# A hybrid RG-LRU and pooling encoder step: the sample tile in groups of four channels, and another end of the last block

**Profiler page.** The page is one execution under the profiler, slowest core; times in us unless marked ns, Lnnn a source line. Parts: engine busy times, 40 slices in busy tenths (PEclk is TensorE's granted clock), DMA queues, the critical chain, the costliest instruction groups (busy, mean ns, idle before and its releaser), DMA issues.

```text
span 974.3 us, 17207 instructions; the slowest of 8 cores (968.8 to 974.3 us)
## 1 busy us (share of the span) xinstructions
PE 950.8 (98%) x4773; PEld 449.2 (46%) x4773; DVE 786.6 (81%) x1223; ACT 773.7 (79%) x1296; POOL 282.0 (29%) x558
## 2 busy tenths in 40 slices
PE   7999999999999999999999999999999999999996
PEld 5544444444444444444444444444444445455553
DVE  4768979786796969869787897878679698887967
ACT  3799797877978678787696969777697969988764
POOL 3422315113242314312212142322226043211222
PEclk8999999999999999999999999999999999999998
DMA  9999959978955549747785476736756356767633
GB/s 227 166 209 256 217 123 178 187 221 258 263 162 141 186 137 261 211 115 213 218 186 175 143 222 209 215 134 177 222 145 201 98 170 213 218 209 237 192 89 114
DMA packets 111072, 183.13 MB, mean 188 GB/s; under 512 B 65281, under 2 KB 69889, under 8 KB 110978
## 3 DMA queue, kind: packets, MB, share of 16 engines
q1 hardware_dynamic: 100608, 162.81, 54.5%
q0 software_dynamic: 10224, 18.94, 13.3%
q10 hardware_dynamic: 146, 0.27, 0.1%
HBM read 157.13 MB, written 29.12 MB: 191 GB/s over the span
## 4 chain that ended last, share of the span: by engine, by line
PE 83%; ACT 6%; issue 5%; DMA 3%; DVE 2%; POOL 0%; SPq 0%; ACTq 0%; DVEq 0%; POOLq 0%
PE psum L933 55%; PE psum L1302 11%; PE psum L1336 10%; PE psum L1343 2%; DMA xb<-xp 2%; DMA wi<-w_rg 1%; PE psum L1020 1%; PE psum L1017 1%; PE psum L1183 1%; ACT wk L1058 1%; ACT wk L1041 1%; ACT wk L1187 0%; ACT L1187 0%; ACT u2t L1314 0%; DVE wk L997 0%
## 5 line engine op out<-in xcount | busy, mean ns | idle before, releaser
L933 PE MATMUL psum<-ut,ring 128*128 128x512 bf16 x2496 | 563.8, 380 | 0.0
L933 PEld LDWEIGHTS psum<-ut,ring 128*128 128x128 bf16 x2496 | 243.6, 98 | 292.4 <-issue 3.5
L997 DVE SCALAR_TENSOR_TENSOR wk<-xw,cvec,wk 128x512 f32<-128x512 f32 x171 | 124.5, 746 | 23.9 <-ACT wk L985 18.8
L1336 PE MATMUL psum<-wpg,u2t 128*128 128x512 bf16 x512 | 119.1, 379 | 1.9 <-ACT wpg L1404 1.5
L1302 PE MATMUL psum<-wout,mg 128*128 128x512 bf16 x512 | 116.7, 379 | 1.1 <-DVE wk L1067 0.7
L834 POOL TENSOR_SCALAR stat<-stat 128x1 f32<-128x1 f32 x98 | 41.8, 428 | 248.4 <-ACT wk L1356 98.8
L933 PE MATMUL psum<-ut,wpg 128*128 128x512 bf16 (+1 forms) x368 | 76.1, 359 | 5.9 <-ACT ut L887 5.8
L1336 PEld LDWEIGHTS psum<-wpg,u2t 128*128 128x128 bf16 x512 | 49.7, 98 | 62.3 <-issue 3.2
L836 POOL TENSOR_TENSOR stat<-stat,negh 128x1 f32<-128x1 f32 x98 | 74.5, 761 | 9.9 <-POOL stat L834 0.4
L1302 PEld LDWEIGHTS psum<-wout,mg 128*128 128x128 bf16 x512 | 49.5, 98 | 60.2 <-issue 2.5
L1082 POOL COPY hst<-wk 128x1 f32<-128x1 f32 x46 | 36.2, 795 | 89.6 <-DVE wk L1077 87.4
(11 more groups left out here) (208 smaller groups left out, 1548.6 us busy)
## 6 DMA issues: line engine op xcount, KB each, us to landing
ring<-win_bf SPq DMA_DIRECT2D x150, 512.0 KB, 4.8
xb<-xp SPq DMA_DIRECT2D x64, 512.0 KB, 7.0
yp<-xb SPq DMA_DIRECT2D x31, 512.0 KB, 3.5
ring<-w_in POOLq DMA_DIRECT2D x16, 512.0 KB, 12.1
win_bf<-ring SPq DMA_DIRECT2D x16, 512.0 KB, 9.1
wpg<-w_in POOLq DMA_DIRECT2D x10, 512.0 KB, 11.4
xb<-w_ple_gate SPq DMA_DIRECT2D x8, 512.0 KB, 6.6
win_bf<-wpg SPq DMA_DIRECT2D x6, 512.0 KB, 16.6
```

What stands on the lines that cost most here:

```text
L933: nd("pe", pe_cost(8, N // cuts), [lambda e, kc=kc, a=a, z=z: e.matmul(b.ap[:, a:z], lhsT=s.ap.rearrange("p (k n) -> p k n", k=8)[:, kc, o ...
L997: nd("dve", dve_cost(N), lambda e, j=j, w=w: e.scalar_tensor_tensor(out=av(), in0=xw()[:, :, 3 - j:W - j], scalar=w, in1=av(), op0=ALU.mul ...
L1336: nd("pe", pe_cost(8, 512), [lambda e, hf=hf, kc=kc, eb=eb, u2t=u2t: e.matmul(eb[hf].ap, lhsT=u2t.ap.rearrange("p (k n) -> p k n", k=8)[:, ...
```

**Starting point.**

| what | value |
|---|---|
| median of 3 runs | 976.49 us (973.47 to 979.55) |
| the profiled execution | 975.85 us |
| its span, slowest core (2) | 974.3 us |
| its shortest core (5) | 968.8 us |
| PE busy | 950.8 us, 98% |
| DVE busy | 786.6 us, 81% |
| ACT busy | 773.7 us, 79% |
| POOL busy | 282.0 us, 29% |

**Computes.**

```python
def mixer_layer(x, p, ...):
    u = rmsnorm(x, norm_mix)
    xl, gl, xp, gp, ml, mp = split(u @ w_in)          # 8, 8, 4, 8, 8, 8 blocks of 128 channels
    xc, new_conv = causal_conv(xl, conv_s, conv_w, conv_b)          # width 4
    r = sigmoid(block_diag(xc, w_a) + b_a); i = sigmoid(block_diag(xc, w_i) + b_i)
    a = exp(-8 * r * softplus(-lam)); b = sqrt(1 - a * a) * i * xc
    h = scan(h = a * h + b)                                          # along time
    pool_out = (w_pool @ (trailing mean of 2/4/8/16 frames - frame) + b_pool) * pool_scale * silu(gp)
    merged = sigmoid(ml) * h * silu(gl) + sigmoid(mp) * pool_out
    x = x + merged @ w_out
    x = x + sigmoid(rmsnorm(x, norm_ple) @ w_ple_gate) * (p @ w_ple)
y = rmsnorm(x, final_norm)
```

**Change tried.**

1. `phase_b` of the sample tile becomes `phase_b_rows`. The eight channel blocks are done in two groups of four. Four projections of 128 columns go into the four quarters of one PSUM bank (`quad`, L1259), so that one instruction can work on 512 columns. Silu, tanh of the merge gates, the copy to `xcb`, square, square root and the products are one instruction for four channel blocks (L1281, L1284, L1286, L1321, L1324, L1339, L1342, L1357, L1370, L1372, L1376, L1389, L1393). Ops with a scale or bias for each channel stay at 128 columns (L1316, L1330, L1354, L1363, L1290), and the scans at 32 (L1381, 16 for a group). Buffers come from `wk`, now with four parts that are tracked apart; `ws` has 4 instead of 14.
2. `last_block` has five parts, of 256, 256, 256, 128 and 128 columns (L1414, L1418). Its sum of squares comes from three Squares (L1435). 1/sqrt is a Sqrt on ACT (L1442) and a reciprocal on DVE (L1445) instead of a pow on POOL; a Sqrt of one column whose value isn't used (L1430) stands ahead of the Squares behind the last tanh. Half 2 of the final scale is one instruction (L1453).
3. The final scale (L1539) of tile 8's block and of tile 7's blocks 1 and 2 is cut in two halves; those of block 2 come behind the last block's last DVE op (`ends`).
4. `ORDER` has other entries for tiles 6, 7 and 8 and for the loads of the sample states (`ss`).

Elsewhere lines only move: L933 is L943 now, L1067 L1077, L1091 L1101, L1187 L1197, L1190 L1200, L1302 L1478, L1307 L1483, L1336 L1511, L1343 L1518, L1350 L1525, L1356 L1531, L1363 L1544.

```diff
-           a1=-14793.788, host=7, sc=0.5, slag=24170.975, hb=2, lb=2, ws=14, sl=2966.681, sy=1594.855, sw=2176.42,
+           a1=-14793.788, host=7, sc=0.5, slag=24170.975, hb=2, lb=2, ws=4, sl=2966.681, sy=1594.855, sw=2176.42,
...
-         "sq8.1": 26944, "ss": -75383, "w0.0": 16814, "w0.1": -23453, "w0.2": -14853, "w0.3": -9982, "w0.4": -25940,
+         "sq8.1": -36343, "ss": -44722, "w0.0": 16814, "w0.1": -23453, "w0.2": -14853, "w0.3": -9982, "w0.4": -25940,
...
+    def whole(self, vals):
+        out = []
+        for v in vals:
+            if isinstance(v, tuple):
+                out.append(v)
+            else:
+                out += [(v, i) for i in range(4 if v.pool == "wk" else 1)]
+        return out
...
-    mkpool("xb", 6, [128, 1024], F32, nsub=2)
+    mkpool("xb", 6, [128, 1024], F32, nsub=3)
...
-    mkpool("wk", 20, [128, 512], F32, reserve=PRM["rw"])
-    mkpool("ws", PRM["ws"], [128, 128], F32, reserve=3)
+    mkpool("wk", 20, [128, 512], F32, nsub=4, reserve=PRM["rw"])
+    mkpool("ws", PRM["ws"], [128, 128], F32)
...
+    def phase_b_rows(S):
...
+        def quad(m0, holds, tag):
+            Z.tag = tag
+            b = Z.val("fb")
+            for k in range(4):
+                m = m0 + k
+                s = w_slot(S["pass"], m // 2, at(m))
+                nd("pe", pe_cost(8, 128), [lambda e, kc=kc, s=s, b=b, k=k, o=(m % 2) * 128: e.matmul(
+                    b.ap[:, cut(k)], lhsT=s.ap.rearrange("p (k n) -> p k n", k=8)[:, kc, o:o + 128], rhs=ut_v()[:, kc, :],
+                    start=(kc == 0), stop=(kc == 7)) for kc in range(8)], reads=[s, (UT, 0), (UT, 4)], writes=[b],
+                   nom=at(m), holds=holds if k == 0 else ())
+            return b
...
+            b_gp = quad(20 + c0, [tg], t_gp)
+            b_mp = quad(36 + c0, [tm], t_mp)
...
+            nd("act", act_cost(512), lambda e, tg=tg, b_gp=b_gp: e.activation(out=tg.ap, in_=b_gp.ap, func=AF.Silu),
+               reads=[b_gp], writes=[tg], nom=n_gp, tset=T_SILU)
...
+                nd("act", act_cost(128, ptrs=2), lambda e, k=k, acc=acc, b_xl=b_xl, c=c0 + k: e.activation(
+                    out=acc.ap[:, cut(k)], in_=b_xl.ap[:, cut(k)], func=AF.Identity,
+                    scale=CV.ap[:, CW + 24 + c:CW + 24 + c + 1], bias=CV.ap[:, CB + c:CB + c + 1]),
+                   reads=[b_xl, CV], writes=[(acc, k)], nom=n_xl)
...
+            for j in (1, 2, 3):
+                for k in range(4):
+                    col = CW + (3 - j) * 8 + c0 + k
+                    nd("dve", dve_cost(128), lambda e, j=j, k=k, col=col, acc=acc, xw4=xw4: e.scalar_tensor_tensor(
+                        out=seg3(acc.ap[:, cut(k)], 4), in0=xw4(k // 2)[:, k % 2, :, 3 - j:L + 3 - j],
+                        scalar=CV.ap[:, col:col + 1], in1=seg3(acc.ap[:, cut(k)], 4), op0=ALU.mult, op1=ALU.add),
+                       reads=[X[k // 2], (X[k // 2], 1), (acc, k), CV], writes=[(acc, k)], nom=n_xl)
...
+            tanhs = []
+            for w_v, W_, dst, hb_ in ((wa_v, WA, aa, HBA), (wi_v, WI, ti, HBI)):
+                b = Z.val("fb")
+                nd("pe", pe_cost(4, 128), [lambda e, k=k, b=b, w_v=w_v, xcb=xcb, c=c0 + k: e.matmul(
+                    b.ap[:, cut(k)], lhsT=w_v[:, c, :], rhs=xcb.ap[:, cut(k)], start=True, stop=True) for k in range(4)],
+                   reads=[xcb, W_], writes=[b], nom=n_ml, holds=[dst])
+                for k in range(4):
+                    tanhs.append(nd("act", act_cost(128, ptrs=1), lambda e, k=k, b=b, dst=dst, o=hb_ + c0 + k: e.activation(
+                        out=dst.ap[:, cut(k)], in_=b.ap[:, cut(k)], func=AF.Tanh, scale=0.5, bias=CV2.ap[:, o:o + 1]),
+                                    reads=[b, CV2], writes=[(dst, k)], nom=n_ml + 500, tset=T_TANH))
+            nd("dve", dve_cost(512), lambda e, ti=ti, acc=acc: e.scalar_tensor_tensor(
+                out=ti.ap, in0=ti.ap, scalar=1.0, in1=acc.ap, op0=ALU.add, op1=ALU.mult),
+               reads=[ti, acc], writes=[ti], nom=n_ml + 1000)
+            Z.tag = "ex%d.%d" % (i_, q)
+            exps = []
+            for k in range(4):
+                n = nd("act", act_cost(128, False, ptrs=2), lambda e, k=k, aa=aa, o=HCL + c0 + k: e.activation(
+                    out=aa.ap[:, cut(k)], in_=aa.ap[:, cut(k)], func=AF.Exp, scale=CV2.ap[:, o:o + 1],
+                    bias=CV2.ap[:, o:o + 1]), reads=[(aa, k), CV2], writes=[(aa, k)], nom=n_ml + 1000, tset=T_EXP)
+                Z.after(n, *tanhs)
+                exps.append(n)
+            a2 = Z.val("wk")
+            Z.tag = "sq%d.%d" % (i_, q)
+            nd("act", act_cost(512, False), lambda e, aa=aa, a2=a2: e.activation(out=a2.ap, in_=aa.ap, func=AF.Square),
+               reads=[aa], writes=[a2], nom=n_ml + 1010)
+            nd("act", act_cost(512, False), lambda e, a2=a2: e.activation(
+                out=a2.ap, in_=a2.ap, func=AF.Sqrt, scale=-0.25, bias=0.25), reads=[a2], writes=[a2], nom=n_ml + 1010,
+               tset=T_SQRT)
+            Z.tag = "h%d.%d" % (i_, q)
+            nd("dve", dve_cost(512), lambda e, a2=a2, ti=ti: e.tensor_tensor(out=ti.ap, in0=ti.ap, in1=a2.ap, op=ALU.mult),
+               reads=[ti, a2], writes=[ti], nom=n_ml + 1010)
+            for sg in range(4):
+                for k in range(4):
+                    a, z = k * 128 + sg * L, k * 128 + sg * L + L
+                    nd("dve", 64 + 2.17 * L, lambda e, a=a, z=z, a2=a2, aa=aa, ti=ti, sg=sg, c=c0 + k: e.tensor_tensor_scan(
+                        out=a2.ap[:, a:z], data0=aa.ap[:, a:z], data1=ti.ap[:, a:z],
+                        initial=sc16_v[:, c, 12 + sg:13 + sg], op0=ALU.mult, op1=ALU.add),
+                       reads=[(aa, k), (ti, k), SC16], writes=[(a2, k)], nom=n_ml + 1010)
...
+        edge = (0, 256, 512, 768, 896, 1024)
+        part = (0, 0, 1, 2, 2)
...
+        n_d = Z.nodes[-1]
+        for n_ in ends:
+            Z.after(n_, n_d)
+        n_ = nd("act", 210, lambda e: e.activation(out=T16.ap[:, 0:1], in_=CV2.ap[:, BPS:BPS + 1], func=AF.Sqrt, scale=0.0),
+                reads=[CV2], writes=[T16], nom=nom, tset=T_SQRT)
+        Z.after(n_, n_t)
+        n_t = n_
+        for k, (a, z) in enumerate(((0, 512), (512, 768), (768, 1024))):
+            n_ = nd("act", act_cost(z - a, False, acc=True), lambda e, k=k, a=a, z=z: e.activation(
+                out=junk.ap[:, 0:z - a], in_=xr.ap[:, a:z], func=AF.Square, accum_out=acc[k].ap[:, 0:1]),
+                    reads=[(xr, k)], writes=[junk, acc[k]], nom=nom)
+            Z.after(n_, n_t)
         nd("dve", 110, lambda e: e.tensor_scalar(
             out=acc[0].ap[:, 1:2], in0=acc[0].ap[:, 0:1], scalar1=acc[1].ap[:, 0:1], scalar2=float(D) * EPS,
-            op0=ALU.add, op1=ALU.add), reads=list(acc), writes=[acc[0]], nom=nom)
-        nd("pool", 510, lambda e: e.tensor_tensor(out=acc[0].ap[:, 1:2], in0=acc[0].ap[:, 1:2], in1=NEGH.ap, op=ALU.pow),
-           reads=[acc[0], NEGH], writes=[acc[0]], nom=nom)
-        for hf in range(2):
-            h_ = slice(hf * 512, (hf + 1) * 512)
-            nd("dve", dve_cost(512), lambda e, h_=h_: e.tensor_tensor(
-                out=xr.ap[:, h_], in0=xr.ap[:, h_], in1=G3.ap[:, h_], op=ALU.mult), reads=[(xr, hf), G3],
-               writes=[(xr, hf)], nom=nom)
-        h_ = slice(0, 512)
-        nd("act", act_cost(512, False, ptrs=1), lambda e, h_=h_: e.activation(
-            out=xr.ap[:, h_], in_=xr.ap[:, h_], func=AF.Copy, scale=acc[0].ap[:, 1:2]), reads=[(xr, 0), acc[0]],
+            op0=ALU.add, op1=ALU.add), reads=list(acc[0:2]), writes=[acc[0]], nom=nom)
+        nd("act", 230, lambda e: e.activation(out=acc[2].ap[:, 0:1], in_=acc[2].ap[:, 0:1], func=AF.Sqrt,
+                                              bias=acc[0].ap[:, 1:2]), reads=[acc[0], acc[2]], writes=[acc[2]], nom=nom,
+           tset=T_SQRT)
+        nd("dve", 110, lambda e: e.reciprocal(out=acc[2].ap[:, 1:2], in_=acc[2].ap[:, 0:1]), reads=[acc[2]],
+           writes=[acc[2]], nom=nom)
+        h_, h2 = slice(0, 512), slice(512, 1024)
+        nd("dve", dve_cost(512), lambda e: e.tensor_tensor(out=xr.ap[:, h_], in0=xr.ap[:, h_], in1=G3.ap[:, h_],
+                                                           op=ALU.mult), reads=[(xr, 0), G3], writes=[(xr, 0)], nom=nom)
+        nd("act", act_cost(512, False, ptrs=1), lambda e: e.activation(
+            out=xr.ap[:, h_], in_=xr.ap[:, h_], func=AF.Copy, scale=acc[2].ap[:, 1:2]), reads=[(xr, 0), acc[2]],
            writes=[(xr, 0)], nom=nom)
-        h2 = slice(512, 1024)
-        nd("dve", dve_cost(512, True, ptr=1), lambda e, h2=h2: e.tensor_scalar(
-            out=xr.ap[:, h2], in0=xr.ap[:, h2], scalar1=acc[0].ap[:, 1:2], scalar2=None, op0=ALU.mult),
-           reads=[(xr, 1), acc[0]], writes=[(xr, 1)], nom=nom)
+        nd("dve", dve_cost(512, ptr=1), lambda e: e.scalar_tensor_tensor(
+            out=xr.ap[:, h2], in0=xr.ap[:, h2], scalar=acc[2].ap[:, 1:2], in1=G3.ap[:, h2], op0=ALU.mult, op1=ALU.mult),
```

(12 more changed lines are left out.)

158 lines of the change are left out of this document (120 added, 38 removed), and 71 rows, old and new, of the table ORDER.

**After the run.** Run time stayed within half a per cent, up by 0.47%.

The changed kernel took 980.79 us (median of 15 runs; the kernel before 975.82, 15 runs), a ratio of 1.0047 with an interval of 1.0033 to 1.0061: 4.6 us slower, half of the 1% (9.8 us) that the forecast took as what a measurement can tell, and 0.8 us from the forecast of 980. The ratio leaves out two of the changed kernel's 15 executions, at 1003.68 and 1135.58 us, in which the cores of one die had a lower granted clock; the medians of all lie 5.0 apart. The profiled execution took 980.75 us.

A forecast was written before the change was run, and what follows sets the result against it. PE was taken as the bound; 975.85 − 2.4 − 1.7 + 0.3 + 4.4 + 1.7 + 1.5 = 979.65, and with the median 0.64 above the profiled execution, 980 us. Forecast band 975 to 983 (chance 0.52); full range 972.5 to 985.

The forecast's parts named there:

- The bound: Whole kernel: PE, busy 796.89 of 800 us between 60 and 860 us; only its waits, clock and tail matter.
- The old wait: PE's 2.2 us wait near 879 us on ACT's L1187 goes, with small fractions around it: −2.4 us.
- The new waits: Chain of 37.2 us against 33.1 of PE's work: 1.7 at L1276/L1259, 2.6 at L1478; +4.4, bounds 0 and 7.
- the list of what to look for: Signs in the profile after, among them a 2 to 3 us wait of L1478 on L1101 near 886 us.
- The clock: PE's granted clock: the fall behind the 2.2 us wait goes, −1.7; one behind L1478's wait comes, +1.7, bounds 0 and 3.4.
- The second fall: A fall of PE's clock behind both places of waiting; upper bound 3.4 us instead of 1.7.
- L943 near 790: One more PE wait, at L943 for the silu L1281, near 790 us: +0.3 us.
- The tail: Behind PE's last matmul: longer last chain, block 7.2's scales and store come last; +1.5 us, bounds +0.5 and +2.5.
- A: Late stretch: DVE or ACT less in arrears at L1350, old wait goes, none comes; 974 us, chance 0.24.
- B: Chain from L1350 starts late through ACT's backlog, deciding from 7 us on; over 1% slower, 989 us, chance 0.06.
- C: Late stretch: old wait stays in another spot (2 to 4 us), chain covered to that extent; 976 to 978, chance 0.14.
- D: Three ACT table switches, two in the chain, one at the end, cost twice: 3.8 us more, 983.5; chance 0.04.

The follow-up runs named there:

- run 6: Changed kernel with 56 transposing DMAs as plain copies, the first group's 16 scans of 32 columns each made twice: 987.34 us, ratio 1.0112.
- run 7: Changed kernel with 56 transposing DMAs as plain copies, the second group's 12 conv steps (L1330) left out: 975.96 us, ratio 0.9992.
- run 1: Changed kernel with SP's bundle of waits moved from ahead of its second-last instruction to ahead of its fourth-last: 977.81 us, ratio 1.0015.
- run 2: Kernel before with SP's bundle of waits moved from ahead of its second-last instruction to ahead of its last store: 977.57 us, ratio 1.0005.
- run 8: Kernel before with plain copies for transposing DMAs, plus an unneeded one-column memset on POOL behind DVE's last scale: 974.93 us, ratio 0.9985.

**Why the prediction was right, and where it wasn't.**

**The bound** was read rightly: PE is the bound, and all of the difference is in waits, clock and tail of the last 250 us. ACT lost 9.1 us of busy time (12 in the forecast) and DVE 3.4 (2.5), core 2 against core 2, and nothing of it came back as time beyond the old wait.

**The old wait, −2.4**: gone, 2.2.

**The new waits, +4.4**: 4.2, as 1.9 at L1276/L1259 (1.7 in the sum) and 2.3 at L1478 (2.6). Runs 6 and 7 show the cause of the larger: 6.4 us of DVE time put into the chain made PE's stretch 6.4 longer, and 3.2 taken out made it 1.8 shorter, until ACT was next. The 4.2 is the difference of two sums that were each short by 0.7 to 0.8 us; that this cancelled was luck. The place in the list of what to look for was wrong: I wrote "near 886 us" for the wait at L1478, which is where the chain begins; it ends 33 us of matmuls later, at 925.97.

**The clock, −1.7 and +1.7**: both 1.7, and on six of eight cores in both, so the cancelling terms held for the slowest core. On three of the six the fall after the change comes ahead of L1478 and covers most of the wait there (core 1, 0.9 instead of 2.3). The second fall that I had in the upper bound didn't come: no core fell twice.

**L943 near 790, +0.3**: not there.

**The tail, +1.5, bounds 0.5 to 2.5**: 2.9, outside its bounds. This is the term that was mis-sized. I counted the chain of arithmetic and the landing of the stores and left out SP's bundle of 72 waits (the code stood in the kernel, and it was hidden before), 1.7 us by run 1. I also took the last store for the end of the kernel before, where POOL's DRAIN was, 0.83 us later (runs 2 and 8); this hid part of the miss. Told from SP's side: SP is through 8.5 us behind PE's last matmul before and 12.2 after, 3.7 later; run 1 takes 1.9 of that away, and the 1.8 left is inside my bounds. The chain itself was longer than I had it by 0.95: from the end of the last tanh (966.79) to the end of the last scale (972.94) it takes 6.15 us, where I had 5.2; the Square of block 2 waits 0.4 for DVE, and each Square brings a read of the accumulator that I hadn't counted apart. The table load took 1.30 to the next start, as assumed. The stores of the last block were to come 0.4 us earlier; the one on ACT is issued 6.26 us behind PE's last matmul (core 4) where it was 5.59 (core 1 of before), 0.7 later. How this splits between the table load, block 2's Square and the pow that went was not tried apart.

Together: the stretch up to PE's end +1.8 and the tail +2.9 make 4.7 for the 4.6 to 5.0 measured; forecast were 3.8, from −4.1 + 0.3 + 4.4 + 1.7 + 1.5. Against the forecast of 980 the tail is 1.4 too long, and the L943 term (0.3), the waits (0.2) and the median of before (976.49 then, 975.82 now) go the other way: it hit the time partly because these cancel.

**Rivals.** A fell with run 7. B's 7 us of backlog never came; run 6 is near to B made by hand, with the time added on DVE and not on ACT, and its price (PE pays each microsecond, and some cores the clock on top) was as B had it. C had the mechanism half right (waits move) and the size wrong. D: the load at L1430 lasts 1.28 and the next instruction begins 1.30 behind its start; no switch costs twice. The 1380 ns of drain that the Trainium skill, "ScalarE: Activation LUTs", section "What ACT_TABLE_LOAD costs", adds aren't in this trace either.

**What to carry to other kernels.**

When small pieces are merged into wide ones to save fixed costs, first ask whether the engine that saves them is waited for; if not, what changes is the chain, and a chain in program order can be summed from single rows and set against the bound engine's work in the same stretch. Here each of the two sums was short by 0.7 to 0.8 us in 34 to 38, and the difference, which is the wait, was right to 0.2; with errors that don't cancel it would have been off by as much as they are. For the end of a program, list everything that the last barrier waits for, on every queue, with the waits that the kernel's helper adds and the idle engines, and not only the last store. A table that orders compute also orders the loads: a better order of one is no better kernel until the other is priced.

**What the runs showed of the hardware that I had not expected.**

POOL's DRAIN at the end of the program ends 4.65 to 4.67 us behind POOL's last operation, whatever that was (a pow of 0.57, 0.86 or 1.46, a memset of 0.10), and the program's end waits for it, with 0.23 us more for the barrier: here the end never came sooner than 4.9 us behind POOL's last operation. A wait on SP for a semaphore that is long satisfied takes 0.05 us; the Trainium skill, "Advanced Engine Details and Errata", section "Network/Comms", has 50 to 100 ns for reading a semaphore, and the trace agrees at its low end, 72 of them cost 3.9 us. Thirty-two scans of 32 columns, of which each second one overwrote what the first had written, took 0.29 us apiece in the mean instead of 0.185 (0.36 to the second, 0.20 to the next pair); whether it is the dependence that costs this wasn't tried apart. Plain copies in place of 56 transposing DMAs made the kernel before 0.29% (0.19 to 0.39%) faster, 2.9 us for the slowest core and 1.5 in the mean over all cores. PE's last 536,000 columns took as long as with transposing ones, so the gain lies ahead of 730 us.
